# Layer 1, second half of the heads: queries and keys produced in feature layout and rotated there

## The diff under test

The pieces of `q1_1` and `k1_1` are cut by columns, and TensorE makes both with `by_features`, two heads to each block of 128 partitions and two blocks to a bank. ScalarE copies the bank to QR with the 32-row half heads exchanged, in four copies (`swap`). VectorE multiplies the bank by a cosine table and the exchanged copy by a signed sine table, both in feature layout, and adds them into QT or KT (`rotate_features`). The tables are loaded by a DMA of GpSimd into a free part of BIG. The turning products and ScalarE's copies of their results are gone for these heads, and `second_half` waits for VectorE's last rotation.

```diff
-    t += rows("q1_0", "k1_0", "v1_0") + z1[:1] + ada(1, 4) + rows("q1_1", "k1_1") + z1[1:2] + ada(1, 5) + last + z1[2:]
+    t += rows("q1_0", "k1_0", "v1_0") + z1[:1] + ada(1, 4) + cols("q1_1", "k1_1") + z1[1:2] + ada(1, 5) + last + z1[2:]
...
+        ROPEF = BIG[:, D + P:D + P + 2 * S].rearrange("p (u s) -> p u s", u=2)
...
             def second_half():
-                for use in ("q1_1.0.T", "q1_1.1.T", "k1_1.0.T", "k1_1.1.T"):
-                    ps.wait_drained(pe, use)
+                pe.wait_ge(roped, len(rot_order))
...
-            attention(1, {0: [lambda: by_tokens("q1_1", 0), lambda: by_tokens("q1_1", 1)],
-                          1: [lambda: head_turn("q1_1", 0, "out"), lambda: by_tokens("k1_1", 0),
-                              lambda: head_turn("q1_1", 1, "out")],
-                          2: [lambda: by_tokens("k1_1", 1), lambda: head_turn("k1_1", 0)],
-                          3: [lambda: by_features("z1_0", 1), lambda: head_turn("k1_1", 1)],
+            attention(1, {0: [lambda: by_features("q1_1", 0), lambda: by_features("q1_1", 1)],
+                          1: [lambda: by_features("k1_1", 0)],
+                          2: [lambda: by_features("k1_1", 1)],
+                          3: [lambda: by_features("z1_0", 1)],
...
+                    pool.dma_start(ROPEF, consts_in[:, n_cst:n_consts].rearrange("p (u s) -> p u s", u=2)).then_inc(ropef_in, 16)
...
+            def swap(name, j):
+                n = rot_index[(name, j)]
+                bank = ps.wait_filled(act, f"{name}.{j}")
+                if rot_order[n - 2][0] == "q1_1":
+                    ps.wait_drained(act, f"q1_1.{j}")
+                for g in range(4):
+                    a, b = 32 * g, 32 * (g ^ 1)
+                    act.activation(QR[b:b + 32, n % 2, :], bank[a:a + 32, :], ACT.Copy,
+                                   scale=-SCALE if name[0] == "k" else 1.0).then_inc(swapped, 1)
...
-            attention(1, {0: [lambda: highs(odd_first + 11)],
-                          1: [lambda: head_turn("q1_1", 0), lambda: highs(odd_first + 12), lambda: head_turn("q1_1", 1),
-                              lambda: highs(odd_first + 13)],
-                          2: [lambda: highs(odd_first + 14), lambda: head_turn("k1_1", 0)],
-                          3: [lambda: highs(odd_first + 15), lambda: gate_half("z1_0.1", 1), lambda: head_turn("k1_1", 1)],
+            attention(1, {0: [lambda: highs(odd_first + 11), lambda: swap("q1_1", 0)],
+                          1: [lambda: swap("q1_1", 1), lambda: highs(odd_first + 12), lambda: highs(odd_first + 13)],
+                          2: [lambda: swap("k1_1", 0), lambda: highs(odd_first + 14)],
+                          3: [lambda: swap("k1_1", 1), lambda: highs(odd_first + 15), lambda: gate_half("z1_0.1", 1)],
...
+            def rotate_features(name, j):
+
+                n = rot_index[(name, j)]
+                use = f"{name}.{j}"
+                by_head = lambda tile: tile.rearrange("p (b s) -> p b s", b=2)
+                table = lambda u: ROPEF[:, u, :].unsqueeze(1).to_broadcast([P, 2, S])
+                bank = ps.wait_filled(dve, use)
+                dve.wait_ge(ropef_in, 16)
+                dve.wait_ge(swapped, 4 * (n - rot_index[("q1_1", 0)] + 1))
+                do.after()
+                do(dve.tensor_tensor(by_head(ROT1), by_head(bank[:, :]), table(0), ALU.mult))
+                ps.drain(dve.tensor_tensor(by_head(ROT2), by_head(QR[:, n % 2, :]), table(1), ALU.mult), use)
+                ps.wait_drained(dve, use)
+                dst = (KT if name[0] == "k" else QT)[:, 4 + 2 * j:6 + 2 * j, :]
+                do(dve.scalar_tensor_tensor(dst, by_head(ROT1), -SCALE if name[0] == "k" else 1.0, by_head(ROT2),
+                                            ALU.mult, ALU.add), roped)
...
-            attention(1, {0: [lambda: gate(0), lambda: lows(odd_first + 10), lambda: rotate("q1_1", 0), lambda: lows(odd_first + 11)],
-                          1: [lambda: rotate("q1_1", 1), lambda: lows(odd_first + 12)],
-                          2: [lambda: rotate("k1_1", 0), lambda: lows(odd_first + 13)],
-                          3: [lambda: rotate("k1_1", 1), lambda: lows(odd_first + 14), lambda: gate(1)],
+            attention(1, {0: [lambda: gate(0), lambda: lows(odd_first + 10), lambda: rotate_features("q1_1", 0), lambda: lows(odd_first + 11)],
+                          1: [lambda: rotate_features("q1_1", 1), lambda: lows(odd_first + 12)],
+                          2: [lambda: rotate_features("k1_1", 0), lambda: lows(odd_first + 13)],
+                          3: [lambda: rotate_features("k1_1", 1), lambda: lows(odd_first + 14), lambda: gate(1)],
```

More of the change, by code:

```diff
@@ L100, in const_table @@
     sizes = [("tri", P), ("negone", P), ("stickadd", P)] if late else [("ident", P), ("ropec", NT * HD), ("ropes", NT * HD), ("maskw", 2 * P), ("csel", 2 * NC),
-             ("cmpadd", NT * NC), ("cmp01", NT * NC), ("cmpfix", NT)]
+             ("cmpadd", NT * NC), ("cmp01", NT * NC), ("cmpfix", NT), ("ropecf", S), ("ropesf", S)]
     out, at = {}, 0
@@ L181, in two_blocks_kernel @@
     cols, n_cols = column_table()
-    cst, n_cst = const_table()
+    cst, n_consts = const_table()
+    n_cst = cst["ropecf"][0]
     cst2, n_cst2 = const_table(late=True)
@@ L314, in two_blocks_kernel @@
         cact_ready, sel_set = sem("cact_ready"), sem("sel_set")
+        ropef_in, swapped = sem("ropef_in"), sem("swapped")
         squares, xg_made, means, rstds, x_hat, x_new = sem("squares"), sem("xg_made"), sem("means"), sem("rstds"), sem("x_hat"), sem("x_new")
@@ L2473, in constants @@
     put("cmpfix", ~reach.any(2))
+    put("ropecf", np.concatenate([c, c, c, c], 1).T)
+    put("ropesf", np.concatenate([-s, s, -s, s], 1).T)
     part = np.arange(P) % 32
```

## What the kernel has to compute

```python
def apply_rope(x, cos, sin):
    half = HEAD_DIM // 2
    x1, x2 = xf[..., :half], xf[..., half:]
    return jnp.concatenate([x1 * cos - x2 * sin, x2 * cos + x1 * sin], axis=-1)

def odd_mixer(h, w_in, w_out, cos, sin):
    proj = jnp.einsum('bsd,de->bse', h, w_in)
    q, k, v, z = jnp.split(proj, _offsets(ODD_SIZES), axis=-1)
    o = moba_attention(q, k, v, cos, sin) * jax.nn.silu(z)
    return jnp.einsum('bse,ed->bsd', o, w_out)

def moba_attention(qc_, kc_, vc_, cos, sin):
    q = apply_rope(split_heads(qc_, C_HEADS), cos, sin)
    k = apply_rope(split_heads(kc_, C_HEADS), cos, sin)
    ...
    s_own = jnp.einsum('bhqd,bhkd->bhqk', qc, kown)
    ...
    p = masked_softmax(jnp.concatenate([s_sel, s_own], axis=-1) * scale, mask)
    ...
```

## The kernel as it stood

| | before |
|---|---|
| time, median of 3 runs (lowest to highest) | 743.96 us (743.87 to 744.55) |
| profiled execution: its own time, and its span | 742.2 us, 740.4 us |
| TensorE busy, granted clock | 723.4 us (98%), 0.998 |
| VectorE busy, ScalarE busy | 513.6 us (69%), 379.9 us (51%) |
| low half of a 1 MB piece on VectorE (L1737), mean | 2278 ns |
| high half of a 1 MB piece on ScalarE (L1220), mean | 1909 ns |
| 225 to 285 us: busy VectorE, ScalarE, of 60 us | 50.9 us, 34.6 us |

### One profiled run, no edit

How to read it: one execution, slowest core, us unless ns; L and a number is a source line. 1 busy time by engine, 2 the same in 40 slices (tenths; PEclk the granted TensorE clock), 3 DMA queues, 4 the chain that set the end, 5 groups by cost and what they waited for, 6 DMA issues and landing times.

```text
span 740.4 us, 12159 instructions
## 1 busy us (share of the span) xinstructions
PE 723.4 (98%) x4991; PEld 623.9 (84%) x4991; DVE 513.6 (69%) x707; ACT 379.9 (51%) x577; POOL 27.8 (4%) x44
## 2 busy tenths in 40 slices
PE   5999999999999999999999999999999999999998
PEld 2687886568888878688989999999988999999886
DVE  2486769647797898885879999847964655546431
ACT  2565567636443766455544355598543644444330
POOL 3000000100000000022000000000000000000000
PEclk9999999999999999999999999999999999999999
DMA  9994546933667333443756545523454654455611
GB/s 367 422 390 163 207 171 243 418 165 135 234 222 290 114 114 122 164 169 126 266 190 205 191 173 185 214 86 114 171 186 155 227 228 155 188 227 178 220 57 58
DMA packets 21958, 146.50 MB, mean 198 GB/s; under 512 B 2588, under 2 KB 2716, under 8 KB 5392
## 3 DMA queue, kind: packets, MB, share of 16 engines
q1 hardware_dynamic: 20880, 142.62, 51.6%
q0 software_dynamic: 752, 2.06, 0.8%
q10 hardware_dynamic: 272, 1.05, 0.4%
HBM read 144.68 MB, written 1.05 MB: 197 GB/s over the span
## 4 chain that ended last, share of the span: by engine, by line
PE 54%; DVE 4%; issue 1%; ACT 1%
PE banks L494 17%; PE banks L495 17%; PE banks L496 17%; DVE QT L2233 2%; DVE WL L1737 1%; PE banks L588 1%; PE banks L968 0%; PE banks L953 0%; DVE KT L2260 0%; PE banks L983 0%; ACT WH L1220 0%; PE banks L972 0%; PE banks L970 0%; PE banks L958 0%; ACT L1667 0%
## 5 line engine op out<-in xcount | busy, mean ns | idle before, releaser
L1737 DVE TENSOR_TENSOR WL<-RAW,WH 128x2048 fp32r<-128x2048 f32 (+1 forms) x103 | 233.5, 2278 | 47.3 <-ACT WH L1220 47.1
L1220 ACT ACTIVATE WH<-RAW 128x2048 fp32r<-128x2048 f32 (+1 forms) x103 | 196.0, 1909 | 69.6 <-PE banks L496 60.9
L494 PE MATMUL banks<-HBOTH,WH 128*128 128x256 f32 x768 | 213.7, 278 | 0.5 <-DVE KT L2268 0.5
L496 PE MATMUL banks<-HBOTH,WL 128*128 128x256 f32 x768 | 212.8, 277 | 0.0
L495 PE MATMUL banks<-HBOTH,WH 128*128 128x256 f32 x768 | 212.7, 277 | 0.0
L494 PEld LDWEIGHTS banks<-HBOTH,WH 128*128 128x128 f32 x768 | 144.3, 188 | 1.8 <-issue 1.7
L495 PEld LDWEIGHTS banks<-HBOTH,WH 128*128 128x128 f32 x768 | 144.2, 188 | 0.1
L496 PEld LDWEIGHTS banks<-HBOTH,WL 128*128 128x128 f32 x768 | 144.2, 188 | 0.0
L494 PE MATMUL banks<-WH,HBOTH 128*128 128x512 f32 (+1 forms) x320 | 128.0, 400 | 1.8 <-DVE HBOTH L1969 0.9
L496 PE MATMUL banks<-WH,HBOTH 128*128 128x512 f32 (+1 forms) x320 | 124.7, 390 | 0.0
L495 PE MATMUL banks<-WL,HBOTH 128*128 128x512 f32 (+1 forms) x320 | 124.6, 389 | 0.0
(11 more groups left out here) (296 smaller groups left out, 911.3 us busy)
## 6 DMA issues: line engine op xcount, KB each, us to landing
RAW<-in_weights_dram SPq DMA_DIRECT2D x114, 1024.0 KB, 4.9
BIG<-in_weights_dram SPq DMA_DIRECT2D x6, 1024.0 KB, 6.9
ROTS<-in_weights_dram SPq DMA_DIRECT2D x4, 1024.0 KB, 7.5
PROBS<-in_weights_dram SPq DMA_DIRECT2D x2, 1024.0 KB, 12.5
RAW<-in_weights_dram SPq DMA_DIRECT2D x2, 816.0 KB, 11.1
GATE<-in_weights_dram SPq DMA_DIRECT2D x3, 512.0 KB, 9.9
X<-in_x_dram ACTq DMA_DIRECT2D x1, 1024.0 KB, 5.6
QT<-in_weights_dram SPq DMA_DIRECT2D x1, 1024.0 KB, 13.5
```

Of the source, the lines that this page charges most:

```text
L494: pe.matmul(out_, lhsT=w[0], rhs=x[0], start=start, stop=False, **more)
L496: return pe.matmul(out_, lhsT=w[1], rhs=x[0], start=False, stop=stop, **more)
L1220: do(act.activation(part(n, 0), RAW[:, slot[n] % RAW_RING, 0:kb * width], ACT.Copy), high_done)
L1737: do(dve.tensor_tensor(part(n, 1), RAW[:, slot[n] % RAW_RING, w], part(n, 0), ALU.subtract), low_done)
```

## Forecast, written ahead of the run

TensorE's own work was taken to set the pace in layer 1's attention, VectorE close behind. Despite TensorE's 1.2 us saving, the fifth pair's scores would come 2.6 us late, with nothing caught up later: 746.5 us, range 743.6 to 748.6.

## Measured

Slower: a run takes 0.84% more time than it did.

The kernel with the change takes 748.84 us (median of 6 runs, 747.34 to 750.17), against 743.18 us for the kernel before in the same comparison. The ratio, estimated from the runs of both kernels, is 1.0084 (the two medians alone give 1.0076), with a 95% interval of 1.0065 to 1.0104: slower, by some 4.8 to 7.7 us. The forecast was 746.5 us, slower, with 748.6 us as the end of its range.

The account below looks back on a forecast made before the run.

Parts of the forecast that it names:

- By TensorE alone the kernel would gain 1.2 us: Layer 1's attention: four feature-major products add 0.8 us, dropped turning products save about 1.9 us; the kernel would end at 742.8 us.
- The chain through ScalarE: Between product and usable heads: VectorE's three operations wait for ScalarE's four copies, queued behind exponentials that wait for VectorE's row minima.
- the 3.7 us of the forecast: Before the fifth pair's scores: TensorE would want to start near 262 but wait for the last rotation, ending near 265.7.
- The fourth pair's minima: VectorE's row minima for the fourth head pair: forecast at 258.1 instead of 254.97, its 1.26 us of idle time used up.
- four copies at about 0.5 us apart, 2.1 us: ScalarE's exchange for each of four pieces: four 512-column copies, 2.1 us estimated, against one copy of 0.60 us before.
- 2.6 us lost: Fifth pair's scores start at 265.7 instead of 263.05, waiting for the last rotation; later steps let TensorE catch up nothing.
- should cost no more: After the wait: VectorE's lag, about 4 us, is smaller than its lead in later steps plus TensorE's slip, so costs nothing further.

## Review

### Why the prediction was right in its direction and wrong in its size

The main cause of the loss is a loop between two engines that became longer than TensorE's step. VectorE's rotation waited for ScalarE's exchange (the four copies that swap the half heads); the weight split and the next row minima stood behind the rotation; ScalarE's exponentials waited for those minima, and the next exchange stood behind the exponentials. One turn took 10.29 us, while TensorE by itself, where nothing holds it up, took 7.4 to 8.3 us for a step. With the split moved ahead of the rotation, and a rounding on ScalarE moved with it, a turn took 8.10 us and the kernel 742.37 us, as before the change (742.46), with every copy of the exchange still made. With the exchange left out it took 741.08 us. Where two traces are compared below, it is from TensorE's scores of the first head pair on, since up to there the code is the same in all kernels.

- **"By TensorE alone the kernel would gain 1.2 us": right.** The sum was 0.8 us more for four products and 1.9 us less for the turning products that are gone. With the exchange left out, the ratio to the kernel before was 0.9985 (0.9973 to 0.9997), and the stretch from the first pair's scores to the end was 1.5 us shorter in the traces.
- **The chain through ScalarE, and that TensorE would wait for the last rotation: right.** The wait was there, 3.42 us. That it lies close to the 3.7 us of the forecast (scores wanted at 262, last rotation done at 265.7) is luck: TensorE had by then spent another 2.7 us in two waits that the forecast did not have. The fourth pair's minima, forecast 3.1 us late, came 4.6 us late (34.17 us behind the first pair's scores, against 29.62 before).
- **The exchange was mis-sized: the first step that failed.** I took four copies at about 0.5 us apart, 2.1 us, with the rotation right behind them; they took 2.43 us, and the rotation began 2.63 us after their start. Each lasted 0.59 us and did not overlap the next, while a 512-column copy of turned queries in the kernel before was followed by the next instruction after about 0.5 us. One exchange stands in the chain for each of the four pieces, so this makes 2.1 us: 1.3 us by the copies, 0.8 us by the handover to VectorE.
- **"2.6 us lost" was too small: 4.69 us.** The fifth pair's scores came 42.39 us after the first pair's, against 37.70 before. By the sum of these rows, the 2.1 us beyond my figure are the four exchanges, each half a microsecond longer than forecast; no run changed the exchange's length alone. Following the queues gave the mechanism, but I did not add up one turn as a period and compare it with TensorE's step.
- **That VectorE's lag "should cost no more" behind the wait: wrong, the second step that failed.** I put everything behind the wait for the last rotation at nothing; it cost 2.67 us. In the idle wait of 3.42 us TensorE's granted clock fell to 0.50, 1.2 GHz, and stayed there until about 272 us, and the next step took 10.80 us instead of 8.13. I priced the wait by its length alone. With TensorE kept busy in it, by 26 products whose results are not used, the clock stayed at 1.00 and that step took 8.13 us. The Trainium skill, "TensorE: Matmul & The Clock Gate", section "What's actually happening", gives an idle TensorE 1.2 GHz and a busy one 2.4 GHz; the trace agrees, with 0.50 behind the wait and 1.00 from 274 us on.
- **VectorE's lag was hidden behind that fall.** With the clock kept, TensorE waited 2.11 us for VectorE at the output product instead of 0.90, and the stretch to the end was only 1.2 us shorter than with the change as it is. Of 7.35 us lost in the traces the loop made about 6.1 (4.69 ahead of the fifth pair's scores, 1.2 by VectorE's lag at the output product, 0.2 not traced) and the clock 1.2; that split rests on one trace each. The median with TensorE kept busy, 748.6 us, does not resolve it, but two of those six executions had a mean granted clock of 1.000, and their spans were 5.7 to 6.7 us longer than the five such executions of the kernel before, about what the loop alone makes in the traces.
- **Two waits that I had missed cost nothing by themselves.** Two feature-major products waited 0.74 and 1.94 us for banks that VectorE had yet to read. With the third product in another bank these waits were gone, the same time came back in others (1.83 and 4.34 us), and the kernel took 750.74 us, no less than with the change as it is.

Forecast were 2.5 us more than the 743.96 us of before; measured were 5.7 us more (748.84 against 743.18), just outside the range, which ended at 748.6. In the traces, from the first pair's scores on, the loss was 7.35 us, some 4.8 us beyond the 2.6 that I had for the wait: 2.1 us by the exchange and 2.67 us behind the wait. The whole spans differ by 6.0 us only (746.4 against 740.4), because the trace of before lost 1.35 us by a fall of the clock ahead of that point. The clock's part in the difference of the medians is therefore not shown: in 18 of 23 executions of the kernel before the mean clock was below 1.000 as well.

### What to carry to other kernels

When a helper engine gets a new stage between two stages of another, add up the whole turn, from one wait round to the same wait one step later, with everything that stands in line in both lists, and compare it with the step of the engine that sets the pace. Work that nobody in the loop needs, such as a weight split, belongs beside the new stage and not behind its consumer; here that took the ratio to the kernel before from 1.0084 to 1.0004. A long wait on TensorE (3.42 us here) is to be priced with the clock behind it (2.67 us in the next step, of which 1.2 us were left at the end), and waits that move when a bank is freed point to a loop elsewhere.

### What the runs showed of the hardware that was not expected

- Four copies of 32 partitions by 512 columns took 2.43 us on ScalarE, 0.589 us each, as much as a copy of 128 partitions by 512 (0.60 us): the number of partitions saved nothing. The Trainium skill, "ScalarE: Activation LUTs", section "What ACT_TABLE_LOAD costs", gives 186 ns plus 0.833 ns a column for an operation with immediate scale and bias on a tile of 128 partitions, by which 512 columns would take 612 ns, an estimate; the 589 ns of the trace are within 4% of that. It also says that operations back to back overlap by about 93 ns, and these four did not: 2.43 us is a little more than four times 0.589.
- The granted clock also fell where the profile shows no idle TensorE. In the trace of the kernel before it was 0.75, 0.50 and 0.90 in the three stretches of 2 us from 160 us, with TensorE counted as busy for the whole of the stretches ahead (16 of the products there had two columns each, 157.42 to 159.26). After the change the same products stood there and the clock was 1.00. Such falls come in one execution and not in another, so traces are best compared from a common point on. TensorE's timeline and the table by stretches of the kernel before:

```profile
157.42 1.84 PE L627 MATMUL banks<-SEL,BIG 128*128 128x2 f32 x16
```

```profile
158.00:160.00 2.00, 2.00 (x18) 1.57 (x19) 0.58 (x2) 0.53 (x2) 0.00 (x0) 1.00 0.03 8
160.00:162.00 2.00, 2.00 (x15) 1.62 (x12) 0.00 (x0) 0.68 (x2) 0.00 (x0) 0.75 0.00 0
162.00:164.00 2.00, 2.00 (x6) 1.61 (x5) 0.42 (x1) 0.61 (x2) 0.00 (x0) 0.50 0.00 0
```

- With 26 products with the identity (3.0 us) in the wait in which the granted clock had fallen to 0.50, it stayed at 1.00 there, in the one trace taken of that.
